# Compressing keys and values in four column groups, with the bias broadcast through another PSUM bank

## The edit

Each half of the compression now has the hidden units cut in two parts of 128 and uses four column groups of 32 partitions (keys low, values low, keys high, values high), with 128 moving columns instead of 256. The hidden values fill 128 partitions by 128 elements, where they filled 64 by 256, and one transpose turns them where there were two. The broadcast of the biases goes through a bank of `psT`. Of the five source banks 5 to 9, two are transposed ahead of the first compression and three behind it.

```diff
@@ -164,7 +164,7 @@
 ADDED = [sum(1 + i2 for _, _, i2 in MG[:k]) for k in range(len(MG))]
 
 
-T_USE = ([("hn", t, g) for t in range(NT) for g in range(2)] + ["pe"] + [("src", i) for i in range(5)]
+T_USE = ([("hn", t, g) for t in range(NT) for g in range(2)] + ["pe", "bc"] + [("src", i) for i in range(5)]
          + ["ckv"] + [("src", i) for i in range(5, 10)] + ["kc"]
          + sum(([("p", u, i) for i in range(2 if t and m != "cmp" else 1)]
                 + [("c", u)] * (u != 3)
@@ -173,7 +173,7 @@
          + [("m", t, g) for t in range(NT) for g in range(2)]
          + [("hn2", t, g) for t in range(NT) for g in range(2)])
 T_AT = {n: i for i, n in enumerate(T_USE)}
-G_USE = ([("z", 0), "bc"] + [("z", n) for n in WIN[1:]] + ["cum", ("idx", 0), ("idx", 1), "kvc", ("cmph", 0), "cumb"]
+G_USE = ([("z", n) for n in WIN] + ["cum", ("idx", 0), ("idx", 1), "kvc", ("cmph", 0), "cumb"]
          + [("s", u) for u in range(4)] + [("cmph", 1)] + [("s", u) for u in range(4, 6)] + ["cmpo"]
          + [("s", u) for u in range(6, len(UNITS))] + [("mg", *k) for k in MG]
          + [("wo", t) for t in range(NT)] + ["router", "pos"] + [("ga", i) for i in range(4)] + ["rows"])
@@ -366,10 +366,10 @@
         xcode = sm_(4)
         kcT = sm_(N_CMP)
         hcT = otmp[:, 0:4 * CAP].rearrange("p (j c) -> p j c", j=2)
-        gx = otmp[0:2 * CAP, :]
+        gx = otmp[:, 0:P]
         vcs = sb("vcs", [N_CMP, DH])
         smask = sb("smask", [P, T])[:, :]
-        gb = smask[0:2 * CAP, :]
+        gb = smask[:, 0:P]
 
         lg = ptb[:, 0:144].rearrange("p (t n) -> p t n", t=2)
         em = ptb[:, 144:272].rearrange("p (t n) -> p t n", t=2)
@@ -721,8 +721,9 @@
                     if not n:
                         pe.wait_ge(s_next_small, SMALL_AT[l])
                         transposes("pe", [pe_in[:, j, :] for j in range(2)] + [pe_in[0:KC, 2, :]])
-                        g = G_use(pe, "bc")
-                        pe.matmul(g[:, 0, 0:80], ones[0:1, :], row[0:1, :], start=True, stop=True).then_inc(S["g"], 1)
+                        bank = T_use(pe, "bc")
+                        pe.matmul(bank[:, 0:80], ones[0:1, :], row[0:1, :], start=True, stop=True)\
+                            .then_inc(S["tp"], 1)
 
                 def head_T(name, t=None):
                     a = tr[:, TSLOT[name], :]
@@ -788,7 +789,7 @@
                     m = pe.matmul(g[:, t, :], head_T("ckv", t), ukv[:, :], start=True, stop=True)
                 m.then_inc(S["g"], 1)
                 pe.wait_ge(S["twin"], len(TWINS))
-                for i in range(5, 10):
+                for i in range(5, 7):
                     src_T(i)
 
                 def compress(half):
@@ -805,12 +806,16 @@
                     w1 = [piece[PLACE[PIECE[("w1", half, n)]]].rearrange("p (c n) -> p c n", n=CMP_HID)
                           for n in range(2)]
                     for c in range(8):
-                        for n in range(2):
-                            m = pe.matmul(g[CAP * n:CAP * (n + 1), 0, 0:CMP_HID], zc[half][:, n, c, :],
-                                          w1[n][:, c, :], start=(c == 0), stop=(c == 7))
+                        for j in range(2):
+                            for n in range(2):
+                                lo = CAP * (2 * j + n)
+                                m = pe.matmul(g[lo:lo + CAP, 0, 0:P], zc[half][:, n, c, :],
+                                              w1[n][:, c, P * j:P * (j + 1)], start=(c == 0), stop=(c == 7))
                     m.then_inc(S["g"], 1)
 
                 compress(0)
+                for i in range(7, 10):
+                    src_T(i)
                 pe.wait_ge(S["kvrope"], 1)
                 bank = T_use(pe, "kc")
                 for i in range(2):
@@ -959,7 +964,7 @@
                         gate_units(1)
                     if u == 3:
                         pe.wait_ge(S["gelu"], 1)
-                        transposes("cmph", [gx[:, P * j:P * (j + 1)] for j in range(2)])
+                        transposes("cmph", [gx])
                     if u == 4:
                         compressed()
                     unit_coef(u)
@@ -1279,7 +1284,7 @@
                 round_piece(2 * (NZ + 2))
                 src_out(9)
                 g, done = G_ready(act, ("cmph", 0))
-                act.activation(gx, g[0:2 * CAP, 0, 0:CMP_HID], ACT.Copy).then_inc(done, 1)
+                act.activation(gx, g[:, 0, 0:P], ACT.Copy).then_inc(done, 1)
                 T_out("kc", tr[:, 20:22, :].rearrange("p n t -> p (n t)"))
                 round_piece(2 * (NZ + 2) + 1)
                 gate_units(1)
@@ -1578,8 +1583,8 @@
                                    ALU.mult)
                         m.then_inc(S["ckvn"], 1)
                     if i == 1:
-                        g, done = G_ready(dve, "bc")
-                        dve.tensor_copy(bc[:, :], g[:, 0, 0:80]).then_inc(done, 1)
+                        bank, done = T_ready(dve, "bc")
+                        dve.tensor_copy(bc[:, :], bank[:, 0:80]).then_inc(done, 1)
                         dve.wait_ge(done, 1)
                     if i >= 2:
                         G_out_upto(dve, ("z", i))
@@ -1738,7 +1743,7 @@
                     combine(u)
                     if u == 2:
                         g, done = G_ready(dve, ("cmph", 1))
-                        link(TT(gx, gx, g[0:2 * CAP, 0, 0:CMP_HID], ALU.add))
+                        link(TT(gx, gx, g[:, 0, 0:P], ALU.add))
                         dve.sem_inc(done, 1)
                         link(TT(gb, gx, gx, ALU.mult))
                         link(TS(gb, gb, 0.044715, 1.0, ALU.mult, ALU.add))
```

## The computation

```python
def nsa_compress(blocks, pe, w1, w2):
    B, n, L, dh = blocks.shape
    z = (blocks + pe).reshape(B, n, L * dh)
    return jax.nn.gelu(z @ w1) @ w2
...
    win = np.arange(n_cmp)[:, None] * NSA_CMP_STRIDE + np.arange(NSA_CMP_LEN)[None, :]
    kc = nsa_compress(k_cmp[:, win], pe_k, w1_k, w2_k)
    vc = nsa_compress(v_cmp[:, win], pe_v, w1_v, w2_v)
```

## Baseline

| what | value |
|---|---|
| median of three runs | 1522.35 us (1521.11 to 1523.63) |
| the profiled execution | 1521.7 us, span 1519.9 us |
| TensorE busy | 1406.8 us, 93% of the span |
| VectorE busy | 529.7 us, 35% |
| ScalarE busy | 425.9 us, 28% |
| granted TensorE clock, mean | 0.97 of full speed |
| weights read | 486.57 MB, 321 GB/s over the span |

### Profiler output for the unedited kernel

The page is one execution under the profiler, slowest core; times in us unless marked ns, Lnnn a source line. Parts: engine busy times, 40 slices in busy tenths (PEclk is TensorE's granted clock), DMA queues, the critical chain, the costliest instruction groups (busy, mean ns, idle before and its releaser), DMA issues.

```text
span 1519.9 us, 16932 instructions
## 1 busy us (share of the span) xinstructions
PE 1406.8 (93%) x6466; PEld 692.6 (46%) x6466; DVE 529.7 (35%) x988; ACT 425.9 (28%) x837; POOL 48.0 (3%) x46
## 2 busy tenths in 40 slices
PE   6999999899989989889999999998999988989886
PEld 6977776622222222222289777674222222222222
DVE  5646766711111111111267476665111111111112
ACT  4655553211111111111256456422111111111111
POOL 0100004000000000000000000220000000000000
PEclk9999999899999999999999999998999999999998
DMA  7545445799999999999945444549999999999993
GB/s 226 194 163 169 162 171 206 285 395 420 421 421 421 419 421 420 420 421 421 381 141 174 161 164 140 193 170 386 421 421 421 420 421 421 420 421 421 421 421 152
DMA packets 107945, 488.82 MB, mean 322 GB/s; under 512 B 14593, under 2 KB 35153, under 8 KB 58706
## 3 DMA queue, kind: packets, MB, share of 16 engines
q1 hardware_dynamic: 107858, 487.65, 80.3%
HBM read 486.57 MB, written 1.05 MB: 321 GB/s over the span
## 4 chain that ended last, share of the span: by engine, by line
PE 44%; SPq 41%; DMA 5%; DVE 5%; issue 2%; ACT 2%; ACTq 0%; DVEq 0%
SPq L620 27%; SPq L625 13%; PE psA L705 10%; PE psA L1080 8%; PE psG L705 7%; PE psG L931 4%; DMA ew<-in_moe_w_up 4%; PE psT L1113 3%; PE psG L983 3%; DMA ring<-in_w_in 2%; PE psG L1126 2%; DVE a_lo L1513 1%; ACT a_hi L1195 1%; PE psG L772 1%; PE psT L868 1%
## 5 line engine op out<-in xcount | busy, mean ns | idle before, releaser
L1080 PE MATMUL psA<-ew,xe 128*32 128x512 f32 x2048 | 476.4, 623 | 67.1 <-DMA ew<-in_moe_w_up 53.9
L1080 PEld LDWEIGHTS psA<-ew,xe 128*32 128x32 f32 x2048 | 138.7, 114 | 401.8 <-issue 397.7
L1113 PE MATMUL psT<-ew,ptb 128*32 128x512 f32 x1024 | 232.1, 595 | 2.5 <-ACT ptb L1386 2.5
L1955 DVE SCALAR_TENSOR_TENSOR ptb<-ptb,psA 64x256 f32<-64x256 f32 x64 | 26.8, 419 | 485.4 <-ACT ptb L1380 485.4
L1380 ACT ACTIVATE ptb<-psA 64x256 f32<-64x256 f32 x64 | 24.2, 378 | 440.3 <-PE psA L1080 440.3
L1967 DVE COPY ysb<-psT 64x512 f32<-64x512 f32 x64 | 44.1, 689 | 273.6 <-PE psT L1113 273.5
L1513 DVE TENSOR_TENSOR a_lo<-ring,a_hi 128x2048 fp32r<-128x2048 f32 (+2 forms) x56 | 120.6, 2165 | 53.3 <-ACT a_hi L1195 52.8
L1113 PEld LDWEIGHTS psT<-ew,ptb 128*32 128x32 f32 x1024 | 54.0, 109 | 164.5 <-issue 161.2
L1126 PE MATMUL psG<-ysb,share 128*128 128x512 f32 x256 | 125.8, 616 | 3.0 <-DVE ysb L1967 3.0
L1396 ACT ACTIVATE ysb<-psT 64x512 f32<-64x512 f32 x64 | 37.8, 591 | 314.0 <-PE psT L1113 314.0
L1195 ACT ACTIVATE a_hi<-ring 128x2048 fp32r<-128x2048 f32 (+2 forms) x56 | 100.7, 1809 | 23.2 <-DMA ring<-in_w_in 20.5
(11 more groups left out here) (288 smaller groups left out, 1294.4 us busy)
## 6 DMA issues: line engine op xcount, KB each, us to landing
ew<-in_moe_w_gate SPq DMA_DIRECT2D x128, 1024.0 KB, 26.1
ew<-in_moe_w_up SPq DMA_DIRECT2D x128, 1024.0 KB, 26.9
ew<-in_moe_w_down SPq DMA_DIRECT2D x128, 1024.0 KB, 26.7
ring<-in_w_gate SPq DMA_DIRECT2D x32, 1024.0 KB, 5.5
ring<-in_w_in SPq DMA_DIRECT2D x20, 884.0 KB, 4.9
ring<-in_w_branch SPq DMA_DIRECT2D x8, 1024.0 KB, 5.0
ring<-in_w_out SPq DMA_DIRECT2D x8, 1024.0 KB, 10.6
ring<-in_nsa_w_k SPq DMA_DIRECT2D x4, 1024.0 KB, 5.5
```

The source lines that it names most:

```text
L1080: m = pe.matmul(psA[lo:lo + CAP, :], xe[:, h, x, c, :], w[x][:, :, c, :], start=(c == 0), stop=(c == KC - 1))
L1113: m = pe.matmul(psY[lo:lo + CAP, f, :], hidT[:, h, j, CAP * x:CAP * (x + 1)], w[x][:, j, 512 * f:512 * f + 512], start=(j == 0), stop=(j = ...
```

## A guess before measuring

The prediction took the expert stage's weight stream, whose loads start when attention ends, to pace the kernel. Its terms, 1.5 + 0.6 + 1.4 = 3.5 us off 1522.35 us, gave 1518.9 us, range 1516.4 to 1522.4 us.

## On the chip

Change in run time: -0.5%.

| kernel | median | lowest to highest | runs |
|---|---|---|---|
| before | 1521.11 us | 1518.3 to 1523.63 us | 5 |
| after | 1513.87 us | 1512.69 to 1515.7 us | 5 |

The ratio of after to before is 0.995, with a 95% interval of 0.9937 to 0.9962: 5.8 to 9.6 us faster. The profiled execution of after has a span of 1512.6 us where that of before has 1519.9 us, so these two traces differ by 7.3 us, about as much as the medians do (7.24 us). The forecast was counted from 1522.35 us, the median of the first three runs of before; the five runs beside the kernel after have 1521.11 us.

What follows compares the result with a forecast made beforehand.

Steps and rivals of the forecast that it cites:

- The bias broadcast, 1.5 us: Between attention's first two column blocks: using a transposes bank removes a 0.74 us wait per layer, counted as 1.5 us.
- The first compression, 0.6 us in all: In attention: compression falls from 3.65 to 2.3 us, but a_lo ends only 0.1 to 0.5 us earlier; 0.3 a layer.
- The second compression, 1.4 us in all: In attention: five VectorE steps shrink from 0.42 to about 0.23 us, TensorE's row is shorter; 0.7 us a layer.
- What attention gives up shifts the end one for one: Expert stage ending each layer: its weight loads start when attention ends, so attention's gain or loss moves the end equally.

## Review

### Why the prediction was wrong

The prediction was that attention gives 3.5 us, that this passes one for one to the end, and that the kernel takes 1518.9 us, at least 1516.4 us. It measured 1513.87 us. The direction was right, the amount about half of the measured 7.24 us. Of the 5.0 us between forecast and measurement, 1.2 us is the starting point: the forecast was counted from 1522.35 us, and the five runs of before have 1521.11 us. The rest is 1.1 us that attention gave beyond its 3.5 us, and about 2.7 us outside attention, for which the sum had no term. Attention's 4.6 us alone, taken from 1522.35 us, would have given 1517.8 us, inside the range; what took the kernel out of it lay outside attention.

**The main cause.** The measured gain is in its larger part attention's: 4.6 us of the 7.3 us by which the two traces differ (2.39 us in layer one, 2.20 us in layer two). Four column groups carry it: with them alone attention was 4.6 us shorter, and the kernel took 1515.24 us beside 1521.87 us, 3.2 to 7.6 us faster. The bias broadcast adds 1.7 us of attention, and the new source order takes 1.6 us away; with the groups and the bias but the old order attention was 6.25 us shorter than before.

**The bias broadcast, 1.5 us.** This held: run alone, it shortened attention by 1.7 us, and the wait of TensorE for ScalarE between the first two column blocks was gone.

**The first compression, 0.6 us in all: mis-sized, it gave 2.0 us.** The mechanism was the one forecast: TensorE's faster compression counts through ScalarE and VectorE, which must round the next gate weights, and the new source order lets ScalarE begin later. After the change the first a_hi starts 108.35 - 96.78 = 11.57 us behind the gate unit's start at 96.78, where before it was 108.44 - 97.94 = 10.50 us: 1.07 us lost. From that a_hi to the second a_lo's start it is then 4.89 us where it was 6.96 us: 2.07 us gained, and 1.0 us a layer is left. The forecast was 0.3 us a layer, and two of its readings were off. It put the compression at 2.3 us, between 1.7 us for a spacing of 27 ns and 2.8 us for the 43 ns of some weight loads of 64 columns; the 64 instructions, with weight loads of 32 columns, came 27 ns apart and took 1.95 us. And it added ScalarE's copies at full length, while the trace has the copy of the hidden values at 110.63 (0.29 us), the next copy at 110.79 (0.62 us) and a_hi at 111.27: starts 0.16 and 0.48 us apart, so small operations overlap in part.

The Trainium skill, on the page TensorEngine Tiling (Array Packing), section "Instruction Overhead", gives each matmul an overhead of about 60 cycles; at 2.4 GHz that would be 25 ns, an estimate. The spacing of 27 ns lies near it, though the columns alone give the same figure: float32 matmuls of 512 columns in this trace start 0.43 us apart, 0.84 ns a column, so 128 columns take 107 ns, and with four groups at once that is 27 ns an instruction. This case doesn't tell the two limits apart.

**The second compression, 1.4 us in all: it gave 1.1 us.** The forecast counted five shorter VectorE steps and a shorter row of TensorE, 0.7 us a layer; only the first showed. The steps of 0.42 us came down to 0.29 us and not to 0.23 us, all five from 1.95 to 1.38 us, and these 0.57 us are what the stretch gave. TensorE's 1.70 us went in large part into waits, 0.50 and 0.39 us of them in front of its next transposes.

**"What attention gives up shifts the end one for one": in the kernel after, 2.7 us came on top.** In the experiments this step held within the noise. The bias broadcast alone gave 1.7 us of attention and 1.2 to 4.1 us in all; the four groups alone 4.6 us and 3.2 to 7.6 us; the source order alone cost 1.6 us and 0.2 to 3.0 us; the groups and the bias with the old order gave 6.25 us and 4.6 to 8.5 us. The kernel after gave 4.6 us of attention and 5.8 to 9.6 us in all, and in its repeat 4.5 us and 4.6 to 9.4 us. What failed is that the sum put everything outside attention at nothing. Three things lie there.

- The end. TensorE's last four matmul instructions wait without a releaser: 3.42 us before, 0.39 and 1.47 us after. The stretch from the last sum over experts to the end was 16.06 us before, 13.95 us after and 14.92 us in the repeat of after. In each of the eight traces the instruction queue moves one packet of 0.02 MB there, and the instruction behind the last wait starts 2.4 to 2.7 us after that packet. Here is the DMA view of the kernel after from 1502.3 to 1506.3 us:

```profile
q8 instruction: 1, 0.02, 1.5%
```

  What differs is how many of the four instructions ran before the last wait. Before and with the source order alone none did, and the stretch is 16.06 and 16.10 us; with the bias alone one did, 15.43 us; with the groups alone and with the unused matmuls two did, 14.82 and 15.21 us; in the kernel after, in its repeat and with the old source order three did, 13.95, 14.92 and 14.25 us. So between about 1.1 and 2.1 us of the gain goes with where TensorE's instructions stand and not with their work. Their number is not the whole of it, since the bias alone left that as it was; and with 63 unused small instructions a layer in the kernel before, the total showed no difference. The Trainium skill, Runtime: NRT & Kernel Launch, section "Instruction fetch mechanics", says that a taken branch to instructions not yet on hand waits for their transfer. TensorE jumps over the overflow experts at this point, and the trace fits that in part: it stands still around a transfer of instructions, but in six of the eight traces one to three of the four instructions, which also lie behind the jump, ran first. That the transfer causes the wait is argued from the times and not shown.
- The last block of experts of a layer takes 7.06 or 8.76 us. In layer two it took 8.76 us before and 7.06 us after, and the experts of that layer are 1.57 us shorter. The same block took 8.76 us in the run of after with the old source order and 7.06 us in the repeat of after, both behind 2.0 us of waiting. The experts of layer two show the two levels: 452.2 to 452.3 us in the four traces with the short last block, 453.8 to 454.1 us in the other four. In layer one the experts were 1.18 us shorter after, though the last block took 7.06 us both times: it started 421.6 us behind the layer's first expert matmul before and 420.5 us after, both times when its weights had landed. Why they landed later in the trace of before isn't known.
- The border between the layers took 2.5 us more in the first trace of after, and 0.7 us more in its repeat, so the larger part of it does not belong to the program.

**What stays open.** All eight traces are single executions, and what lies outside attention is read from them alone. Both traces of after have the short last block in both layers (experts 452.2 to 452.3 us); of the other kernels only the one with the source order alone has that too (452.56 and 452.28 us). Attention's 4.6 us lies below the first interval of the total, 5.8 to 9.6 us, and at the edge of the second, 4.6 to 9.4 us; with the 1.1 to 2.1 us of the end it would lie inside the second and reach into the first (an estimate from the stretches). Whether the last blocks belong to the program's timing, or these executions were lucky, wasn't settled.

### What to carry to other kernels

Narrow matmuls are worth spreading over all four column groups where their moving side can be cut. Reckon the gain at the next unit's last input, here the rounded weights of ScalarE and VectorE, and count their small copies by the distance of their starts.

Take an order apart from the speed-up with which it came: removing two bank waits of TensorE (0.73 and 0.20 us) cost 0.8 us a layer, because ScalarE then waited 3.04 us for its data, and ScalarE's rounded weights set the next unit's start.

For a change of a few microseconds, compare stretches of the trace and not the totals alone: the kernel with the old source order had 1.6 us less attention than the kernel after and did not come out faster in its total (1514.82 us beside 1513.45 us).

### What the runs showed of the hardware

- Four column groups with 128 moving columns of float32 each issue a weight load and a matmul every 27 ns (64 in 1.95 us), two groups with 256 columns every 107 ns (32 in 3.65 us). All four groups use the same 128 rows. A load lasts 110 ns, four times the spacing, so the loads run beside other instructions, and both spacings are what the columns alone take at 0.84 ns each, shared among the groups.
- Identical expert blocks behind identical 2.0 us waits run at a granted clock of 1.00 (7.06 us) or 0.81 (8.76 us). The Trainium skill, TensorE: Matmul & The Clock Gate, section "What's actually happening", has the clock at 1.2 or 2.4 GHz and its rise varying from run to run; the two durations agree with that.
- A VectorE step on 128 by 128 values takes 0.29 us and one on 64 by 256 takes 0.42 us: the same number of values in twice the partitions saved less than half.
- In all eight traces TensorE stood still near the program's end, and its next instruction started 2.4 to 2.7 us after a packet of 0.02 MB on the instruction queue. The more of the last four matmul instructions ran before that wait, the shorter the end: 16.1 us with none, 14.0 to 14.9 us with three.
